# The boundary between sub-layers of a transformer trunk: table set, last squares, last evacuation and second weight split rearranged

### What does this kernel compute?

```python
def rmsnorm(x, g):
    x32 = x.astype(jnp.float32)
    y = x32 * lax.rsqrt(jnp.mean(x32 * x32, -1, keepdims=True) + EPS)
    return (y * g.astype(jnp.float32)).astype(x.dtype)

def swiglu(h, wg, wu, wd):
    return (jax.nn.silu(h @ wg) * (h @ wu)) @ wd

def modulate(x, g_pre, shift, scale):
    return (rmsnorm(x, g_pre) * (1 + scale[:, None]) + shift[:, None]).astype(x.dtype)

def add_residual(x, y, g_post, gate, weight):
    return (x + weight * gate[:, None] * rmsnorm(y, g_post)).astype(x.dtype)
...
    for l in range(DEPTH):
        ...
        xl = add_residual(xl, swiglu(modulate(xl, g[0], ml[:, 0], ml[:, 1]), ffn_w_gate[l, 0], ffn_w_up[l, 0],
                                     ffn_w_down[l, 0]), g[1], ml[:, 2], 0.5)
        hl = modulate(xl, g[2], ml[:, 3], ml[:, 4])
        ...   # mixer: latent attention and mLSTM in layer 0, windowed attention in layer 1
        xl = add_residual(xl, yl, g[3], ml[:, 5], 1.0)
        ...   # a second feed-forward in the same way
```

### What was edited?

- The last tile's squares are no longer added into `ssq` by VectorE. TensorE first multiplies the ones with the sums of the first seven tiles, then with the newest squares, into the same PSUM banks. The count of `ssq_done` is KT for a sub-layer in place of KT + 1.
- For the last tile the gated evacuation comes behind the squares.
- ScalarE is given a load of the table set `natural_log_exp_and_others` by hand, ahead of its wait for the last product.
- Of the two splits of the next sub-layer's first chunks, the second goes behind the second norm: on ScalarE right behind Exp, on VectorE behind the last residual add.

```diff
--- before.py
+++ after.py
@@ -1468,21 +1468,25 @@
                             nc.scalar.copy(causal_b[:, :, i, :], causal[:]).then_inc(attn_const, 1)
                     act.wait_ge(mods_ready, min(s["f"], 2) + 2)
 
-                    def dn_block(b, par, next_tiles, chunk=chunk, n=n, gate0=gate0):
+                    def dn_block(b, par, next_tiles, chunk=chunk, n=n, gate0=gate0, last=False):
                         if next_tiles:
-                            for q in (2, 3):
+                            for q in (2, 3)[0:1 if last else 2]:
                                 split_hi(act, 2 * b + (chunk + q), q % 2, next_tiles)
+                        if last:
+                            nc.scalar.preload_act_table_set("natural_log_exp_and_others")
                         act.wait_ge(w_used, 2 * b + (chunk + 2))
-                        evacuate_gated(y, b, 2 * par, gate0)
-
-                        act.wait_ge(ssq_done, b + ((KT + 1) * n + 1))
+                        if not last:
+                            evacuate_gated(y, b, 2 * par, gate0)
+                        act.wait_ge(ssq_done, b + (KT * n + 1) - int(last))
                         nc.scalar.activation(halves(sq[:, par, :]), bank_pair(2 * par),
                                              ACT.Square).then_inc(sq_ready, 1)
+                        if last:
+                            evacuate_gated(y, b, 2 * par, gate0)
                     with act.Fori(0, KT // 2 - 1) as i:
                         for par in range(2):
                             dn_block(2 * i + par, par, 11)
                     dn_block(KT - 2, 0, 11)
-                    dn_block(KT - 1, 1, 8 if si + 1 < len(SUBS) else 0)
+                    dn_block(KT - 1, 1, 8 if si + 1 < len(SUBS) else 0, last=True)
                     chunk += 2 * KT
                 else:
                     nblk = s["tiles_in"]
@@ -1509,17 +1513,24 @@
                     act.wait_ge(out_stored, 16 * (4 + 2 * s["layer"]))
                     for b in range(KT // 2):
                         if b < KT // 2 - 1 or si + 1 < len(SUBS):
-                            for q in (2, 3):
+                            for q in (2, 3)[0:2 if b < KT // 2 - 1 else 1]:
                                 split_hi(act, 2 * b + chunk + q, q % 2, 8)
                         for q in range(2):
                             t = 2 * b + q
+                            if t == KT - 1:
+                                nc.scalar.preload_act_table_set("natural_log_exp_and_others")
                             act.wait_ge(w_used, chunk + t + 1)
-                            evacuate_gated(y_m, t, 2 * (b % 2) + q, gate0)
-                            act.wait_ge(ssq_done, t + ((KT + 1) * n + 1))
+                            if t < KT - 1:
+                                evacuate_gated(y_m, t, 2 * (b % 2) + q, gate0)
+                            act.wait_ge(ssq_done, t + (KT * n + 1) - int(t == KT - 1))
                             nc.scalar.activation(halves(sq_m[:, t % 2, :]), bank_pair(2 * (b % 2) + q),
                                                  ACT.Square).then_inc(sq_ready, 1)
+                            if t == KT - 1:
+                                evacuate_gated(y_m, t, 2 * (b % 2) + q, gate0)
                     chunk += KT
                 rms(2 * n + 1, msq_ready, n + 1)
+                if si + 1 < len(SUBS):
+                    split_hi(act, chunk + 1, 1, 8)
 
 
         @block.vector
@@ -1643,18 +1654,20 @@
 
                     nc.vector.memset(ssq[:], 0.0).then_inc(ssq_done, 1)
 
-                    def dn_block(b, par, next_tiles, chunk=chunk, n=n):
+                    def dn_block(b, par, next_tiles, chunk=chunk, n=n, last=False):
                         if next_tiles:
-                            for q in (2, 3):
+                            for q in (2, 3)[0:1 if last else 2]:
                                 split_lo(dve, 2 * b + (chunk + q), q % 2, next_tiles)
+                        if last:
+                            return
                         dve.wait_ge(sq_ready, b + (KT * n + 1))
-                        dve.wait_ge(ssq_done, b + ((KT + 1) * n + 1))
+                        dve.wait_ge(ssq_done, b + (KT * n + 1))
                         nc.vector.tensor_tensor(ssq[:], ssq[:], sq[:, par, :], ALU.add).then_inc(ssq_done, 1)
                     with dve.Fori(0, KT // 2 - 1) as i:
                         for par in range(2):
                             dn_block(2 * i + par, par, 11)
                     dn_block(KT - 2, 0, 11)
-                    dn_block(KT - 1, 1, 8 if si + 1 < len(SUBS) else 0)
+                    dn_block(KT - 1, 1, 8 if si + 1 < len(SUBS) else 0, last=True)
                     chunk += 2 * KT
                 else:
                     nblk = s["tiles_in"]
@@ -1669,15 +1682,14 @@
                     chunk += 2 * nblk
                     for b in range(KT // 2):
                         if b < KT // 2 - 1 or si + 1 < len(SUBS):
-                            for q in (2, 3):
+                            for q in (2, 3)[0:2 if b < KT // 2 - 1 else 1]:
                                 split_lo(dve, 2 * b + chunk + q, q % 2, 8)
                         if b == 0:
                             dve.wait_ge(out_stored, 16 * (4 + 2 * s["layer"]))
                             nc.vector.memset(ssq_m[:], 0.0).then_inc(ssq_done, 1)
-                        for q in range(2):
-                            t = 2 * b + q
+                        for t in range(2 * b, min(2 * b + 2, KT - 1)):
                             dve.wait_ge(sq_ready, KT * n + t + 1)
-                            dve.wait_ge(ssq_done, t + ((KT + 1) * n + 1))
+                            dve.wait_ge(ssq_done, t + (KT * n + 1))
                             nc.vector.tensor_tensor(ssq_m[:], ssq_m[:], sq_m[:, t % 2, :], ALU.add).then_inc(ssq_done, 1)
                     chunk += KT
 
@@ -1695,6 +1707,8 @@
                     if k:
                         added(k - 1)
                 added(KT - 1)
+                if si + 1 < len(SUBS):
+                    split_lo(dve, chunk + 1, 1, 8)
 
 
         @block.gpsimd
@@ -1808,12 +1822,14 @@
                                 pe.wait_ge(sq_ready, KT * n + 2 * (b - 1))
                             product(4 * (b % 2) + 2 * q, q, hx_hi, hx_lo, 0, 8, True, True)
                     chunk += KT
-                pe.wait_ge(ssq_done, (KT + 1) * (n + 1))
+                sums, newest = (ssq, sq[:, 1, :]) if s["kind"] == "ffn" else (ssq_m, sq_m[:, 1, :])
+                pe.wait_ge(ssq_done, KT * (n + 1))
+                for h in range(2):
+                    nc.tensor.matmul(ps[:, h, 0:TH], ones[:], sums[:, h * TH:(h + 1) * TH], start=True, stop=False)
                 pe.wait_ge(sq_ready, KT * (n + 1))
-                sums = ssq if s["kind"] == "ffn" else ssq_m
                 for h in range(2):
-                    last = nc.tensor.matmul(ps[:, h, 0:TH], ones[:], sums[:, h * TH:(h + 1) * TH],
-                                            start=True, stop=True)
+                    last = nc.tensor.matmul(ps[:, h, 0:TH], ones[:], newest[:, h * TH:(h + 1) * TH],
+                                            start=False, stop=True)
                 last.then_inc(msq_ready, 1)
 
 
```

### What did one profiled run look like?

The page is one execution under the profiler, slowest core; times in us unless marked ns, Lnnn a source line. Parts: engine busy times, 40 slices in busy tenths (PEclk is TensorE's granted clock), DMA queues, the critical chain, the costliest instruction groups (busy, mean ns, idle before and its releaser), DMA issues.

```text
span 3020.4 us, 41344 instructions
## 1 busy us (share of the span) xinstructions
PE 2752.8 (91%) x17227; PEld 2562.9 (85%) x17243; DVE 1442.0 (48%) x2097; ACT 902.5 (30%) x1242; POOL 6.0 (0%) x7
## 2 busy tenths in 40 slices
PE   3999999798977787999998999999799997999997
PEld 3999999693445586999997899999697896999997
DVE  7888321424666737775223664222565525222222
ACT  3333321422331144222223322222433335333221
POOL 0000000000000000000000000000000000000000
PEclk7999999898986798999999999999899998999998
DMA  5565221120000023553221442222130011222221
GB/s 220 195 215 174 84 77 62 63 76 5 0 9 1 1 63 121 187 183 123 85 77 50 152 146 90 70 87 74 45 99 18 1 43 42 70 76 76 85 71 60
DMA packets 71923, 255.07 MB, mean 84 GB/s; under 512 B 10957, under 2 KB 12397, under 8 KB 71441
## 3 DMA queue, kind: packets, MB, share of 16 engines
q1 hardware_dynamic: 71824, 253.73, 24.4%
HBM read 247.59 MB, written 3.49 MB: 83 GB/s over the span
## 4 chain that ended last, share of the span: by engine, by line
PE 85%; DVE 9%; ACT 3%; issue 1%; DMA 1%; SPq 1%; DVEq 0%; ACTq 0%
PE ps L1720 70%; PE ps L693 2%; PE ps L473 2%; PE ps L1748 1%; PE ps L463 1%; DVE out_e L577 1%; DVE hs L1228 1%; ACT w_hi L343 1%; PE ps L913 1%; PE ps L679 1%; DVE xT L1692 1%; PE ps L988 1%; DVE w_lo L349 1%; PE ps L682 1%; PE ps L681 1%
## 5 line engine op out<-in xcount | busy, mean ns | idle before, releaser
L349 DVE TENSOR_TENSOR w_lo<-w_raw,w_hi 128x1024 fp32r<-128x1024 f32 (+1 forms) x284 | 373.0, 1315 | 1134.7 <-ACT w_hi L343 1134.5
L1720 PE MATMUL ps<-hx_hi,w_hi 128*128 128x320 f32 x3488 | 803.8, 312 | 77.9 <-DVE hx_lo L1590 63.5
L1720 PE MATMUL ps<-hx_lo,w_hi 128*128 128x320 f32 x3488 | 801.1, 311 | 0.0
L1720 PE MATMUL ps<-hx_hi,w_lo 128*128 128x320 f32 x3488 | 800.0, 311 | 0.0
L343 ACT CAST w_hi<-w_raw 128x1024 fp32r<-128x1024 f32 (+1 forms) x284 | 318.0, 1123 | 1386.5 <-PE ps L1720 1366.6
L1720 PEld LDWEIGHTS ps<-hx_hi,w_hi 128*128 128x128 f32 x3488 | 589.3, 190 | 83.0 <-issue 66.4
L1720 PEld LDWEIGHTS ps<-hx_lo,w_hi 128*128 128x128 f32 x3488 | 590.3, 190 | 0.0
L1720 PEld LDWEIGHTS ps<-hx_hi,w_lo 128*128 128x128 f32 x3488 | 589.1, 190 | 0.0
L1720 PE MATMUL ps<-hh_hi,w_lo 128*128 128x320 f32 x1408 | 320.9, 309 | 0.0
L1720 PE MATMUL ps<-hh_lo,w_hi 128*128 128x320 f32 x1408 | 320.8, 309 | 0.0
L1720 PE MATMUL ps<-hh_hi,w_hi 128*128 128x320 f32 x1408 | 320.6, 309 | 0.0
(11 more groups left out here) (244 smaller groups left out, 2350.0 us busy)
## 6 DMA issues: line engine op xcount, KB each, us to landing
w_raw<-in_ffn_gu SPq DMA_DIRECT2D x176, 512.0 KB, 3.3
ring_a<-in_ada_w SPq DMA_DIRECT2D x96, 512.0 KB, 4.6
w_raw<-in_ffn_dn SPq DMA_DIRECT2D x64, 704.0 KB, 4.0
ada_top<-in_ada_w SPq DMA_DIRECT2D x32, 512.0 KB, 4.9
w_raw<-in_even_in SPq DMA_DIRECT2D x16, 512.0 KB, 3.2
w_raw<-in_odd_in SPq DMA_DIRECT2D x12, 512.0 KB, 4.4
first_a<-in_ada_w SPq DMA_DIRECT2D x10, 512.0 KB, 11.7
w_raw<-in_even_out SPq DMA_DIRECT2D x8, 512.0 KB, 3.3
```

The costliest lines, as they stand in the source:

```text
L349: nc.vector.tensor_tensor(w_lo[:, slot, 0:tiles * P], w_raw[:, slot, 0:tiles * P], w_hi[:, slot, 0:tiles * P], ALU.subtract).then_inc(lo_d ...
L1720: last = nc.tensor.matmul(ps[:, out_bank + h, 0:TH], w, a[:, k, h * TH:(h + 1) * TH], start=(start and w is wh and a is hi), stop=(stop an ...
```

### What were the times without the change?

| | value |
|---|---|
| time, median of 3 runs | 3012.91 us (3012.8 to 3022.61) |
| the profiled execution's own time | 3022.2 us |
| its span in the profile | 3020.4 us |
| TensorE matmul busy | 2752.8 us, 91% |
| VectorE busy | 1442.0 us, 48% |
| ScalarE busy | 902.5 us, 30% |
| mean granted TensorE clock | 0.946 |
| chain that ended last | TensorE 85%, VectorE 9%, ScalarE 3% |

### What was expected?

The prediction took TensorE to bound the kernel, with 85% of the chain that ended last. It took off 22.6 us before Ln and at the end and 14.1 us of table loads, 36.7 us in all: 2976 us, range 2962 to 2991.

### Faster or slower?

Run time went down by 1.4%.

| | before | after |
|---|---|---|
| median | 3017.5 us (4 runs, 3012.8 to 3022.61) | 2973.62 us (4 runs, 2971.56 to 2975.09) |
| ratio | | 0.9857, 95% interval 0.9839 to 0.9874 |
| span in the profile | 3020.4 us | 2969.8 us |
| TensorE matmul busy | 2752.8 us | 2741.7 us |
| ScalarE busy | 902.5 us | 881.9 us |

What follows compares the result with a forecast made beforehand.

Steps and rivals of the forecast that it cites:

- The tables: In the norms, eleven of twelve Exp table loads, 1.28 us each, leave the chain; Ln's were already hidden: 14.1 us.
- The stretch to Ln: From last product to Ln or the end: 3.15 us removed three times, 5.2 twice, 2.75 once, 22.6 us in all.
- the passes with the ones: Sums' matmuls before Ln: eight passes had taken 2.44 us on a busy TensorE, so the remaining stretch was set at 2.55.
- The moved split: Behind the norm, 1.04 us on ScalarE and a VectorE half fall into waits; nothing was counted for them.
- The forecast risk: In the product stretches, shorter rests cost granted clock: 2.5% of 2567 us, 64 us, giving 3040 us; slower 0.02.

### Why the time came out as it did

The prediction was 2976 us, from 36.7 us off the boundaries between sub-layers; measured were 2973.6 us, 43.9 less than the median of before. The direction and the mechanism hold; some terms were mis-sized, and one part was not in the sum.

- **Main cause.** The change shortens the boundaries, where TensorE waits for a chain through ScalarE and VectorE. From the last product to Ln the six of them took 38.55 us and now take 13.13; from Ln to Exp's end the eleven norms behind the first took 31.3 us and now take 17.3. That is 39.5 us of the 50.6 us between the two profiled executions (3020.4 and 2969.8 us).
- **The tables** were put at 14.1 us: eleven Exp loads of 1.28 us leave the chain, while Ln's loads were hidden under TensorE already. With only the load of the joint table set by hand added the kernel before went from 3019.1 to 3005.1 us, and the trace has 14.1 us. This step was right. Ln to Exp's end fell by 1.28 us each time, the load's own duration. The Trainium skill, "ScalarE: Activation LUTs", section "What ACT_TABLE_LOAD costs", gives 1283 ns for a load, as here, and some 1380 ns more for a drain at each switch; of a drain of that size the trace shows nothing, since Exp starts 1.31 us behind Ln's end with the load in between, and 0.03 us without it. The Trainium skill says on the same page, "Table sets: the hidden batching unit", that one set, `natural_log_exp_and_others`, holds both functions, so that Ln then Exp needs one load; in the kernel before each norm made two, and only the load by hand brought it to none on the chain.
- **The stretch to Ln** was put at 22.6 us and measured 25.4. Mis-sized was the cost of the passes with the ones. After the change all eight stand in 2.17 us at the full granted clock, where 2.44 had been taken, and the stretch is 2.19 us and not 2.55: 2.2 of the missing 2.8 us. The 2.44 us were those of eight passes at the same clock that began behind a rest of TensorE of 0.13 us; after the change they begin straight behind the product. Before, the four passes behind the wait ran wholly or partly at the lower clock (2.0 to 2.5 us, where four at full clock take 1.1 to 1.4), up to the 6.17 us of one feed-forward boundary where 5.7 was taken for all three.
- **Which part gave it.** Moving the second weight split behind the norm took 12.6 us off the stretch to Ln alone (some 11.4 without the end of the kernel, where there is no split to move), more than the sums on TensorE with the late evacuation, 7.6 us alone. The split is the larger as it held up two tiles' work after a mixer, and as the passes behind the shorter rest ran at full clock at the feed-forward boundaries (1.36 us where they took 2.0 to 2.5). Without the load by hand all reordering together gave 20.4 us, as Ln's table load then stood behind the evacuation (3.02 us to Ln in place of 2.19). So 5.0 us are due to the two changes together. The prediction did not name this; its term of 22.6 us holds only with both.
- **The moved split costs nothing**, as forecast: the stretches from Exp to the next Ln are 87.5 us, 88.1 before.
- **The forecast risk**, that shorter rests would cost granted clock in the products, did not come: the four feed-forward stages took 1883.9 us before and after, and the mean clock rose from 0.946 to 0.958.
- **What the sum did not hold:** the profile of after is shorter by a further 10.5 us in the two mixers, whose products on TensorE are the same. In the second part of the first mixer, from the mLSTM's start to the last output product, the same work took 240.5 us at a granted clock of 0.78 before and 230.1 us at 0.82 after; the first part was 3.1 us longer after. The change may have no part in this: the kernel before took 3012.8, 3012.9, 3022.1 and 3022.6 us, and the profiled execution 3022.2 us. The shorter two lie 39.2 us above the median of after, which is about what the boundaries give. But none like them was profiled, so it is not shown that the mixers are the 9.5 us between the two pairs, and the four executions of the changed kernel all lie within 3.5 us. The changed kernel with its first boundary made 8.5 us longer had this part in 226.9 us in the profiled execution, of 2969.6 us, but its four others took 2983.0 to 2988.2 us. So a late arrival does not always make it long, and whether it does at times is open. Whether the change causes any of the 10.5 us is not settled. The forecast's small distance from the measured time, 2.4 us, is partly luck: its gain was 7.2 us short of the 43.9 measured, but it subtracted 36.7 us from a median of 3012.9, which with a fourth execution became 3017.5. The Trainium skill, "TensorE: Matmul & The Clock Gate", "What's actually happening", says that the number of slow matmuls after a kernel's start differs from run to run of one kernel; here the clock differs in the middle of a kernel, and no run shows that the cause is the same.

### What carries over to other kernels?

At a boundary where the main engine waits, list what stands in each helper engine's program between the last product and the norm: work for the next stage put there early (here a 1.04 us weight split) delays everything behind it, and is free a few microseconds later. When work is taken off a chain, look for what had been hidden under it (here Ln's table load), and move that too, or part of the gain goes. Judge a gain of a per cent by the stretches that the change touches, as the same untouched stretch can differ by 10 us between the profiles of two kernels.

### What had not been expected of the hardware

- Four float32 passes of the ones over 640 columns took 1.08 us straight behind a product, 1.36 us after a rest of 2.64 us, and 2.04 to 2.50 us after 3.64 us. A rest of 2.64 us was followed by 2.50 us too, at the end of the kernel before and, with the moved split alone, behind the first mixer. A chain's matmuls behind a wait can so cost twice as much, and shortening the wait can save more than the wait.
- The same products in the second part of the first mixer, some 960 matmuls, took from 226.9 to 240.7 us in six profiles, with the granted clock at 0.78 where it was long and 0.81 to 0.82 where it was short.
